# Order of the last two expert passes in a mixture-of-experts step

### What is the reference?

```python
hid = jax.nn.silu(jnp.einsum('td,edf->tef', t, w1)) * jnp.einsum('td,edf->tef', t, w3)   # d 1024, f 256
hid = hid * combine[:, :, None]                    # zero but for two experts of a token
return jnp.einsum('tef,efd->td', hid, w2)
```

### What was edited?

For the eighth pass alone, the ninth pass's up-projection (TensorE), silu (ScalarE) and gate (VectorE) are moved from before to behind the down-projection, eviction and store of the eighth. This holds in both layers.

```diff
# ScalarE, experts_routed
-                    if p + 1 < PASSES:
+                    if p + 1 < PASSES - 1:
                         silus(l, p + 1)
...
                     act.dma_start(y_slots[p * P:p * P + P, :], y_slot[:, b, :]).then_inc(s_yst[l][b], 16)
+                    if p == PASSES - 2:
+                        silus(l, PASSES - 1)
# VectorE, experts_routed
-                    if p + 1 < PASSES:
+                    if p + 1 < PASSES - 1:
                         gate(l, p + 1)
...
                     dve.tensor_copy(y_slot[:, b, 512:D], bank[5][:, :]).then_inc(s_y1[l], 1)
+                    if p == PASSES - 2:
+                        gate(l, PASSES - 1)
# TensorE, experts_routed
-                    if p + 1 < PASSES:
+                    if p + 1 < PASSES - 1:
                         up(p + 1, range(KD // 2))
...
-                    if p + 1 < PASSES:
+                    if p + 1 < PASSES - 1:
                         up(p + 1, range(KD // 2, KD))
...
                     down(p)
+                    if p == PASSES - 2:
+                        up(PASSES - 1, range(KD))
```

### What does the profiler show before the change?

One profiled execution on the slowest core, in us unless ns is written; L12 is line 12 of the kernel. 1 busy time (PEld: TensorE's weight loads), 2 busy tenths in 40 slices (PEclk: granted clock), 3 DMA queues, 4 the chain that ended last, 5 costly groups with the idle time before them and its releaser, 6 DMA issues.

```text
span 746.4 us, 11055 instructions
## 1 busy us (share of the span) xinstructions
PE 665.9 (89%) x4600; PEld 339.1 (45%) x4600; DVE 286.5 (38%) x635; ACT 158.9 (21%) x316; POOL 32.6 (4%) x88
## 2 busy tenths in 40 slices
PE   4699999999989867999977889999997499999784
PEld 2555555557755533333322544456654233333242
DVE  0504678366512374122100445920525721211027
ACT  2301000254421241111111430131013311111023
POOL 2000000000000001010001100000000111010030
PEclk9999999999999986999989999999999789999998
DMA  8996030769983377899996894543745788999852
GB/s 366 383 426 275 37 140 1 302 270 426 421 337 140 127 325 282 302 386 416 428 426 280 303 423 191 225 169 126 325 169 198 299 305 307 414 419 430 361 198 84
DMA packets 27555, 213.61 MB, mean 286 GB/s; under 512 B 2768, under 2 KB 6640, under 8 KB 15856
## 3 DMA queue, kind: packets, MB, share of 16 engines
q1 hardware_dynamic: 17568, 182.06, 60.2%
q0 software_dynamic: 4320, 15.73, 6.0%
q10 hardware_dynamic: 5616, 15.09, 5.1%
HBM read 199.62 MB, written 13.25 MB: 285 GB/s over the span
## 4 chain that ended last, share of the span: by engine, by line
PE 75%; DVE 12%; DMA 6%; issue 3%; ACT 2%; POOL 1%; SPq 0%; POOLq 0%; DVEq 0%; ACTq 0%
PE bank L1465 29%; PE bank L1709 18%; PE bank L1724 8%; PE bank L1804 4%; DVE work L855 3%; DMA ring<-in_ada_w 3%; PE bank L1518 2%; PE bank L1399 2%; DVE work L858 2%; DMA state<-y_slots,index 2%; PE bank L1611 2%; DVE xT L858 2%; DVE state L899 1%; PE bank L1690 1%; DMA y_slots<-work 1%
## 5 line engine op out<-in xcount | busy, mean ns | idle before, releaser
L1465 PE MATMUL bank<-state,ring 128*128 128x384 f32 x416 | 136.4, 487 | 1.2 <-ACT state L622 1.2
L1709 PE MATMUL bank<-ring,work 128*32 128x512 f32 x896 | 110.8, 639 | 7.9 <-issue 7.9
L1465 PEld LDWEIGHTS bank<-state,ring 128*128 128x128 f32 x416 | 78.2, 190 | 54.8 <-issue 2.3
L1465 PE MATMUL bank<-work,ring 128*128 128x384 f32 x256 | 83.4, 487 | 0.3 <-DVE work L855 0.3
L1465 PEld LDWEIGHTS bank<-work,ring 128*128 128x128 f32 x256 | 48.3, 190 | 34.9 <-DVE work L855 1.3
L1709 PEld LDWEIGHTS bank<-ring,work 128*32 128x32 f32 x896 | 29.2, 116 | 74.3 <-issue 74.2
L1256 DVE COPY work<-bank 128x512 f32<-128x512 f32 x18 | 12.4, 690 | 111.3 <-PE bank L1694 111.3
L1724 PE MATMUL bank<-ring,work 128*32 128x512 f32 x448 | 50.9, 595 | 2.6 <-ACT work L742 2.6
L858 DVE SCALAR_TENSOR_TENSOR work<-ring,csil,work 128x768 f32<-128x768 f32 x56 | 52.5, 1010 | 0.0
L858 DVE SCALAR_TENSOR_TENSOR xT<-bank,mod,xT 128x128 f32<-128x128 f32 x64 | 22.5, 411 | 68.2 <-PE bank L1465 67.0
L1804 PE MATMUL bank<-ring,state 128*128 128x512 f32 x96 | 41.9, 594 | 2.4 <-ACT state L622 2.4
(11 more groups left out here) (213 smaller groups left out, 716.8 us busy)
## 6 DMA issues: line engine op xcount, KB each, us to landing
ring<-in_moe SPq DMA_DIRECT2D x24, 2048.0 KB, 10.2
ring<-in_ada_w SPq DMA_DIRECT2D x12, 3072.0 KB, 15.1
ring<-in_moe SPq DMA_DIRECT2D x24, 1024.0 KB, 18.0
work<-in_ada_w SPq DMA_DIRECT2D x3, 3072.0 KB, 10.2
work<-in_moe SPq DMA_DIRECT2D x4, 2048.0 KB, 11.9
state<-in_moe SPq DMA_DIRECT2D x4, 2048.0 KB, 14.2
y_slots<-work ACTq DMA_DIRECT2D x16, 512.0 KB, 10.1
ring<-in_gm_in SPq DMA_DIRECT2D x4, 2048.0 KB, 7.6
```

Source lines behind the costliest of these rows:

```text
L1465: mm = pe.matmul(ps[:, 0:T], w[:, k, j * P:j * P + P], x[:, k, :], start=(k == 0), stop=(k == KD - 1))
L1709: mm = pe.matmul(bank[p % 2][rows, :], h_slotT[:, p % 2, k * P + BLOCK * n:k * P + BLOCK * n + BLOCK], held(place_of(e))[:, k * 512:k * 51 ...
```

### How fast was the old version?

| what | value |
|---|---|
| time, median of 3 runs (lowest to highest) | 745.26 us (744.76 to 746.59) |
| span of the profiled execution | 746.4 us |
| TensorE busy | 665.9 us (89%) |
| bytes moved | 213.61 MB, 286 GB/s over the span |
| layer 1: TensorE idle before the ninth up-projection | 3.74 us, to 385.75 |
| layer 1: ninth down-projection, its product, last summed tile | start 401.07, 407.28, 420.19 |
| layer 2: TensorE idle before the ninth up-projection | 4.18 us, to 697.69 |
| layer 2: ninth down-projection, its product, last summed tile | start 712.05, 718.03, 727.47 |
| store of the eighth pass, issue to landing | 6.58 us (layer 1), 2.62 us (layer 2) |
| granted TensorE clock 386.0 to 392.3, and 697.7 to 703.3 | 0.59, 0.70 |

### What was expected?

TensorE was taken to be bound by waiting for weights, with no work removed. The second layer's +6 us and the first's +3 us sum to +9, less about 1 for store, gather and clock: 753.5 us, range 749 to 758.

### What happened to the run time?

Slower: a run takes 1.2% more time than it did.

The changed kernel takes 756.25 us (median of 4 runs, 755.52 to 756.66) against 745.92 us of the kernel before in the same comparison (4 runs, 744.76 to 749.64): 10.3 us more, a ratio of 1.0125 with a 95% interval of 1.0092 to 1.0157. The two profiled spans differ by less, 754.0 against 746.4 us. A time is about 2.0 us longer than the span of the same execution in every run here (756.07 against 754.0), so the profiled execution of the kernel before, with a span of 746.4 us, took some 748.4 us and was above the usual; over 35 executions its time ran from 742.16 to 748.83 us with a median of 745.76.

What follows compares the result with a forecast made beforehand.

Steps and rivals of the forecast that it cites:

- The landing: Second layer, eighth down-projection: expert 13's down weights land at about 703.8 us, some 6 us after the ninth up-projection starts before the change.
- The reduced clock: Second layer, eighth down-projection: at the reduced clock that follows the idle stretch it takes about 5.4 us, ending at 709.2.
- The exposed chain: Second layer, after the ninth up-projection: silu, gate, transposes and copy, no longer hidden, take 2 us before the ninth down-projection.
- The step in front of the ninth down-projection: Ninth down-projection starts at 718.4 instead of 712.05 in the second layer, 6.3 us later; first layer about 6.1 us.
- The room of the layers: End of each layer's experts: first-layer gathers end 3.2 us behind TensorE and absorb half, +3 us; second absorbs nothing, +6 us.
- The store: Eighth pass's store: leaves some 1 to 2 us earlier, and TensorE no longer waits for it.
- a last 1 us: Whole kernel: about 1 us taken off the +9 us for the store, the gather and a clock that may fall less.
- The first layer's term: First layer: the step costs about 6.1 us, the gathers absorb half, leaving +3 us.

Runs made afterwards that it cites:

- run 75: Not a label, but part of "run 75 times": the unchanged kernel before, executed 75 times in three comparisons, took from 741.79 to 749.82 us.

### Why was the prediction right?

The forecast was 753.5 us, 749 to 758, slower with a chance of 0.90; measured were 756.25 us against 745.92, a ratio of 1.0125 (1.0092 to 1.0157).

The main cause of the slowdown: the changed kernel does the eighth pass's down-projection first, but its weights land last. TensorE stood idle for 9.36 us in the first layer and 9.71 us in the second, waiting for the down weights of expert 13, which had been issued behind the up weights of experts 14 and 15 and landed about 33 us after their issue with the DMA engines full (share 1.00, 422 GB/s). Before, the up-projection, whose weights were there 6 us earlier, ran in that time. With only the two pairs of loads exchanged in the queue, the changed kernel took 748.27 us, 1.0038 of the kernel before: two thirds of the loss gone. With the same exchange in the kernel before, that one took 758.07 us. This pair also shows that it is not the ninth pass's silu, gate and turn being exposed, which the exchange leaves as they are. Some 4 of the 10.3 us are the reduced clock that the long wait brings, as the second step below shows; the rest is the wait itself.

The steps of the prediction, one by one:

- The landing. The forecast had the down weights there at about 703.8 us in the second layer, 6 us after the up-projection used to start; the same 6 us put them at about 391.8 in the first. TensorE started at 391.83 in the first layer. In the second it started at 706.62, in a run in which the seventh pass's store had been issued 3.04 us later than in the profile before (697.39 against 694.35): the same moment, seen from there. Right to a few tenths.
- The reduced clock. The down-projection was given 5.4 us in the second layer instead of 3.6; it took 6.40 there and 5.08 in the first. The forecast's sum had no net cost in it, since the old up-projection had lost as much in the profile before (5.34 us). The runs give it one. With extra matmuls in TensorE's gap the changed kernel took 751.52 us, about 4 us less, and its down-projections 3.62 us each; the kernel before with its own gap filled took 745.46 us, no less than without. The median granted clock of whole executions moved with the time, from 0.949 to 0.963 in the changed kernel and from 0.959 to 0.960 in the one before. With the gap filled in both, 6.1 us of the 10.3 remain for the wait. The Trainium skill (TensorE: Matmul & The Clock Gate, in its part on the clock gate) puts the clock down to how busy the array has lately been. By that rule a busy array keeps its clock, and the trace with the gap filled agrees, 3.62 us against 6.40.
- The exposed chain. From the end of the ninth up-projection to the ninth down-projection 2 us were expected; it is 1.87 us (719.88 to 721.75). Before, 1.6 us passed between the end of the eighth down-projection and the ninth (710.44 to 712.05), so this part costs 0.3 us, not 2. The sum had this right, since it compared the two starts.
- The step in front of the ninth down-projection. It was expected 6.3 us later in the second layer and 6.1 in the first; counted from the seventh pass's store it came 6.7 and 4.5 us later.
- The room of the layers. The forecast had the first layer absorb half, +3 us, and the second nothing, +6. With the change in the first layer alone the kernel took 748.47 us (about +3), in the second alone 753.96 us (+7.3 by the ratio, +8.3 by the medians, the interval from 5.0 to 9.7). The first layer's loss is mostly hidden because its old end was set by the gathers, which ended behind TensorE: from the seventh pass's store to the first addition to `xT` it took 39.84 us instead of 39.20, 0.6 more. In the second layer the same stretch took 39.57 us instead of 34.99.
- The store. It was expected 1 to 2 us earlier; counted from the seventh's store it was issued 2.6 us sooner in the first layer (14.8 against 17.4) and 0.4 sooner in the second, and was of no use, since TensorE had become the last.

The path and the size came out, but the number is nearer than its parts. With TensorE's gap filled in both kernels, that is with the clock kept through it, the same stretch is 5.6 us longer in the second layer (38.68 against 33.06), close to the 6 forecast, and 1.1 us longer in the first (38.93 against 37.86), where 3 were forecast. The other 4 us are clock, for which the sum had nothing and from which it even took off part of a last 1 us, for a clock that might fall less. It did not fall less: a wait of over 9 us met the reduced clock in all six cases profiled, one of 3.5 to 4.2 us, as the kernel before has it, in four of six. The first layer's term was too large and the clock's was missing, and they made up for each other; that much was luck.

One difference between the two profiles belongs to no term: the first group of matmuls of the gMLP (the stage behind the first layer's experts) took 22.54 us instead of 20.84, with the granted clock between 436 and 438 us at 0.50 where it had been 1.00. The change is not its cause. Over the profiles of all 13 kernels of this study the same 48 records took 20.84 us in seven and 22.49 to 22.54 us in six, and the one with the change in the second layer alone, which up to there does what the kernel before does, took 22.53. The one with the change in the first layer alone took 20.84.

### What carries over to other kernels?

When two pieces of work are exchanged, look at the queue that feeds them: the order of the work and the order of the loads are one decision, and here each order of work was 8 to 12 us faster with its own order of loads. Where both pieces are short of weights, a smaller first load (the last up weights in halves, each with its own wait) pays only if the piece that stands next in line has its data too: the kernel before took 745.6 us with the halves alone (0.9987, no clear gain), the changed one 748.27 us with the loads in its order and 740.61 us with both. And a result moved forward is worth only what its landing gains: with the eighth down-projection between the two halves of the ninth up-projection, the store left 4.0 us sooner and landed 0.9 us sooner, among the loads that had still to come, and the kernel took 746.65 us, no less than before.

### What did the runs show of the hardware?

Whether a short gap costs TensorE its clock differs from one profile to the next. Behind the same gap of 3.5 to 4.2 us the first half of the ninth up-projection took 3.64, 5.34 or 6.29 us, and the first gMLP matmuls took 20.84 or 22.5 us, in kernels that do the same work there. A shorter gap can cost it too: in front of the ninth pass's product TensorE stands idle for 2.3 to 2.7 us, and of the 26 such products profiled (both layers of 13 kernels) 22 took 7.0 to 7.1 us, one 6.83 and only three 5.40, the time at full clock; in the second layer of the kernel before the granted clock was 1.00 in that gap and 0.50 from 719 to 722 us, with the product running. The Trainium skill says of the same gate that the number of matmuls at the lower clock is run-variable (TensorE: Matmul & The Clock Gate, under "What's actually happening"), and these rows agree.

The clock goes with much of the spread of a time. The kernel before, run 75 times in three comparisons, took from 741.79 to 749.82 us. Its 22 executions with a granted clock of 0.956 or less have a median of 747.9 us, its 16 with 0.962 or more one of 743.7 us, and over all 75 time and clock correlate with -0.73. So a single pair of profiles (7.6 us apart here, where the medians are 10.3 apart) is a poor measure of a change of 1%.

The landing time of a load in a full queue belongs to the queue and not to the load: 1 MB of down weights took 24 to 33 us from issue to landing in the first layer of the kernel before, and with the down weights of experts 12 and 13 exchanged with the up weights of 14 and 15 in the same queue it took 20 to 27 us. A store of 512 KB, on another queue, took 2.62 us with the loads done and 6.6 to 9.7 us among them. The Trainium skill (DMA: Bandwidth & Descriptors, in its section on queues, rings and completion order) states that the queues of both issuing engines are rings on the same 16 DMA engines; by that a store shares its bandwidth with the loads, and the 9.65 against 2.62 us agree.
